# Transposing the normalised input column block by column block after all tiles, small loads on ScalarE's queue, padding rows, and one projection group a step earlier

**Trace summary.** The page is one execution under the profiler, slowest core; times in us unless marked ns, Lnnn a source line. Parts: engine busy times, 40 slices in busy tenths (PEclk is TensorE's granted clock), DMA queues, the critical chain, the costliest instruction groups (busy, mean ns, idle before and its releaser), DMA issues.

```text
span 1438.8 us, 18292 instructions
## 1 busy us (share of the span) xinstructions
PE 1311.8 (91%) x6926; PEld 520.0 (36%) x6926; DVE 456.1 (32%) x1217; ACT 261.2 (18%) x598; POOL 135.2 (9%) x182
## 2 busy tenths in 40 slices
PE   7999998988899999999989998997898988997893
PEld 4445545545233333333323332332232322332231
DVE  2024446536432231323322232321132322321232
ACT  2034444421011110101101011100010100110012
POOL 1000000045010100100101001010000110010000
PEclk9999998999899999999999999999999998998997
DMA  8131111045799999999999999999999999999973
GB/s 294 58 118 59 59 59 59 1 173 215 278 400 398 408 417 380 395 403 401 398 404 404 396 397 393 409 394 404 401 390 402 407 398 377 384 398 400 409 317 124
DMA packets 57271, 452.63 MB, mean 315 GB/s; under 512 B 10088, under 2 KB 10088, under 8 KB 24144
## 3 DMA queue, kind: packets, MB, share of 16 engines
q1 hardware_dynamic: 47360, 424.88, 72.9%
q0 software_dynamic: 6176, 16.79, 4.9%
q10 hardware_dynamic: 3600, 9.07, 1.7%
HBM read 438.24 MB, written 16.79 MB: 316 GB/s over the span
## 4 chain that ended last, share of the span: by engine, by line
PE 70%; DMA 25%; DVE 2%; ACT 1%; issue 1%; POOLq 0%; ACTq 0%; SPq 0%; DVEq 0%
PE bank L1406 23%; DMA ring<-in_w_gate_up_dram 23%; PE bank L1453 9%; PE bank L1430 8%; PE bank L1206 8%; PE bank L1288 4%; PE bank L1203 4%; PE bank L1468 4%; PE bank L1366 2%; PE bank L1226 1%; PE bank L1263 1%; PE bank L1245 1%; PE bank L1396 1%; PE bank L1436 1%; DMA h_rows<-ring 1%
## 5 line engine op out<-in xcount | busy, mean ns | idle before, releaser
L1406 PE MATMUL bank<-ring,big 128*64 128x512 f32 x2048 | 489.9, 623 | 63.3 <-DMA ring<-in_w_gate_up_dram 60.5
L1406 PEld LDWEIGHTS bank<-ring,big 128*64 128x64 f32 x2048 | 146.2, 141 | 342.8 <-issue 249.1
L1453 PE MATMUL bank<-ring,big 128*64 128x512 f32 x1024 | 236.3, 597 | 0.1
L1067 DVE TENSOR_SCALAR big<-bank 128x256 f32<-128x256 f32 x64 | 27.2, 424 | 376.6 <-PE bank L1406 376.6
L1453 PEld LDWEIGHTS bank<-ring,big 128*64 128x64 f32 x1024 | 69.3, 136 | 131.3 <-issue 124.7
L1430 PE MATMUL bank<-ring,big 128*32 128x512 f32 x1024 | 114.8, 601 | 0.0
L1206 PE MATMUL bank<-ring 128*128 128x512 f32 x256 | 112.3, 596 | 0.0
L691 ACT ACTIVATE big<-big 128x256 f32<-128x256 f32 x64 | 26.6, 416 | 367.8 <-DVE big L1067 367.8
L451 POOL TENSOR_TENSOR pausing<-onesrow 1x1 f32<-1x1 f32 x65 | 12.7, 196 | 848.9 <-PE bank L1366 572.0
L1103 DVE TENSOR_SCALAR big<-bank,gate 64x512 f32<-64x512 f32 x32 | 24.1, 752 | 189.8 <-PE bank L1453 189.8
L699 ACT COPY big<-bank 128x256 f32<-128x256 f32 x64 | 24.2, 377 | 283.8 <-PE bank L1436 283.8
(11 more groups left out here) (182 smaller groups left out, 1061.9 us busy)
## 6 DMA issues: line engine op xcount, KB each, us to landing
ring<-in_w_gate_up_dram SPq DMA_DIRECT2D x128, 2048.0 KB, 27.1
ring<-in_w_down_dram SPq DMA_DIRECT2D x64, 2048.0 KB, 25.2
ring<-in_w_in_dram SPq DMA_DIRECT2D x6, 2048.0 KB, 14.1
ring<-in_w_out_dram SPq DMA_DIRECT2D x2, 2048.0 KB, 8.2
ring<-in_x_dram SPq DMA_DIRECT2D x4, 512.0 KB, 5.7
ring<-negc_rows ACTq DMA_DIRECT2D x1, 2048.0 KB, 7.1
h_rows<-ring ACTq DMA_DIRECT2D x4, 512.0 KB, 4.2
acc_rows<-ring ACTq DMA_DIRECT2D x4, 512.0 KB, 10.4
```

The source lines that it names most:

```text
L1406: last = nc.tensor.matmul(sc_bank[p][h * PAIR:(h + 1) * PAIR, :], x[:, k, 0:PAIR], w[:, k % 2, q * 512:(q + 1) * 512], start=False, stop=( ...
L1453: last = nc.tensor.matmul(down_bank[half * PAIR:(half + 1) * PAIR, :], actT[:, q // 2, jj, (q % 2) * PAIR:(q % 2 + 1) * PAIR], w[:, q % 2, ...
```

**Starting point.**

| what | value |
|---|---|
| time, median of 3 runs | 1440.61 us (1438.9 to 1441.26) |
| the profiled execution's own time | 1440.61 us |
| its span | 1438.8 us |
| busy TensorE (matmul), VectorE, ScalarE, GpSimd | 1311.8, 456.1, 261.2, 135.2 us |
| chain that ended last: PE, DMA, DVE, ACT | 70%, 25%, 2%, 1% |
| memory traffic | 452.63 MB, 315 GB/s over the span |
| TensorE idle ahead of L1406, most of it behind expert weights | 63.3 us |
| TensorE busy, 0 to 17 us, by the profile of that stretch | 7.81 us |
| TensorE busy, 17 to 79 us | 61.98 us |
| TensorE busy, 210 to 246 us | 28.66 us |

**Computes.**

```python
def reference(x, attn_norm_g, w_in, b_forget, fox_out_g, sb_out_g, w_out, ffn_norm_g,
              w_router, b_router, w_gate_up, b_gate_up, w_down, b_down, final_norm_g):
    h = rmsnorm(x, attn_norm_g)                       # (1, 512, 1024)
    proj = h @ w_in                                   # [qA|kA|vA|forget|qB|kB|vB], 6 x 512 + 8 columns
    log_f = log_sigmoid(f_logit + b_forget)
    y_a = rmsnorm(forgetting_attention(q_a, k_a, v_a, log_f), fox_out_g)
    y_b = rmsnorm(stick_breaking_attention(q_b, k_b, v_b), sb_out_g)
    x = x + concatenate([y_a, y_b], axis=-1) @ w_out
    h2 = rmsnorm(x, ffn_norm_g).reshape(b * s, d)
    x = x + moe_ffn(h2, w_router, b_router, w_gate_up, b_gate_up, w_down, b_down).reshape(b, s, d)
    return rmsnorm(x, final_norm_g)
```

**Patch.** The four tiles are now normalised first. TensorE waits for all four and then makes 32 transposes in eight groups, one for each block of 128 columns, alternating between the two projection banks. ScalarE moves the even groups to `colsT` and VectorE the odd ones, each with one gain per partition. The small loads (gains, forget weights, biases) go from SyncE's queue, after four weight pieces, to ScalarE's, ahead of its first compute instruction. Two DRAM buffers get 128 more rows, which are filled with zeros from a scratch row block in the ring. The last projection group moves from attention step 16 to step 15. Left out below are the declarations of semaphores and the further places where a wait for `scattered` counts 16 more for the transfer that fills the padding rows.

```diff
@@ -55,8 +55,8 @@
             return ctx.enter_context(nc.semaphore(name))
 
 
-        h2_rows = nc.dram_tensor("h2_rows", [SEQ, D], F32, kind="Internal").ap()
-        acc_rows = nc.dram_tensor("acc_rows", [SEQ, D], F32, kind="Internal").ap()
+        h2_rows = nc.dram_tensor("h2_rows", [SEQ + P, D], F32, kind="Internal").ap()
+        acc_rows = nc.dram_tensor("acc_rows", [SEQ + P, D], F32, kind="Internal").ap()
         negc_rows = nc.dram_tensor("negc_rows", [HEADS, SEQ], F32, kind="Internal").ap()
 
 
...
@@ -319,15 +321,6 @@
             for t in range(NT):
                 sp.dma_start(xres[:, t, :], xv[:, t, :]).then_inc(x_in[t], 16)
             for n in range(MIX_PIECES):
-                if n == MIX_SLOTS:
-                    with nc.allow_non_contiguous_dma(reason="gains, one per partition"):
-                        sp.dma_start(w_f[:], w_in[:, OFF_F:OFF_F + HEADS].rearrange("(k p) c -> p k c", p=P)).then_inc(f_in, 16)
-                        sp.dma_start(bf_c[:], b_forget.rearrange("(h a) -> h a", a=1)).then_inc(f_in, 16)
-                        sp.dma_start(g_mix[:, 0:4], fox_out_g.rearrange("(k p) -> p k", p=P)).then_inc(mix_in, 16)
-                        sp.dma_start(g_mix[:, 4:8], sb_out_g.rearrange("(k p) -> p k", p=P)).then_inc(mix_in, 16)
-                        sp.dma_start(g_moe[:].rearrange("p (s r) -> p s r", r=2), ffn_norm_g.rearrange("(s p r) -> p s r", p=P, r=2)
-                                     ).then_inc(mix_in, 16)
-                    sp.dma_start(br_b[:], b_router.rearrange("(a h) -> a h", a=1).to_broadcast([P, NE])).then_inc(r_in, 16)
                 if n >= MIX_SLOTS:
                     sp.wait_ge(proj_done, 4 * (n - MIX_SLOTS + 1))
                 sp.dma_start(mix_tile(n), mix_source(n)).then_inc(mixed[n % MIX_SLOTS], 16)
...
@@ -412,6 +405,7 @@
                                                pattern=[[step, width]], channel_multiplier=mult)
 
             tri(ident[:], 0.0, 1.0, ALU.not_equal, -1, 1).then_inc(consts, 1)
+            nc.gpsimd.memset(zrow, 0.0).then_inc(zero_ok, 1)
             nc.gpsimd.memset(onescol[:], 1.0).then_inc(consts, 1)
             tri(identb[:], 0.0, 1.0, ALU.not_equal, -1, 1).then_inc(consts, 1)
             tri(mask_strict[:], 0.0, NEG, ALU.is_gt, -1, 1).then_inc(consts, 1)
...
@@ -433,6 +427,8 @@
                            allow_small_or_imprecise_dtypes=True).then_inc(consts, 1)
             nc.gpsimd.memset(item_b[:], -FAR).then_inc(consts, 1)
             nc.gpsimd.memset(pausing[:], 0.0).then_inc(paused, 1)
+            pool.wait_ge(zero_ok, 1)
+            pool.dma_start(acc_rows[SEQ:SEQ + P, :], zrow).then_inc(scattered, 16)
 
 
             for c in range(NPAIR):
...
@@ -477,6 +473,7 @@
             pool.wait_ge(bdown_ready, 1)
 
             pool.wait_ge(h2_out, 16 * NT)
+            pool.wait_ge(pads_out, 16)
             pool.wait_ge(idx_ready, 1)
             gather(idx[0], BLK)
             pool.wait_ge(count_ready, 1)
...
@@ -508,8 +505,7 @@
                     by_count(i + 2, gather, idx[(i + 2) % 4])
                 pool.wait_ge(y0_ready, i + 1)
                 pool.wait_ge(y1_ready, i + 1)
-                if i > 0:
-                    pool.wait_ge(scattered, i * 16)
+                pool.wait_ge(scattered, i * 16 + 16)
                 pause(1)
                 by_count(i, scatter, idx[i % 4])
 
...
@@ -556,6 +552,16 @@
             nc.scalar.preload_act_table_set("natural_log_exp_and_others")
             with nc.allow_non_contiguous_dma(reason="gains, one per partition"):
                 act.dma_start(g_attn[:], attn_norm_g.rearrange("(k p) -> p k", p=P)).then_inc(g_in, 16)
+                act.dma_start(g_mix[:, 0:4], fox_out_g.rearrange("(k p) -> p k", p=P)).then_inc(g_in, 16)
+                act.dma_start(g_mix[:, 4:8], sb_out_g.rearrange("(k p) -> p k", p=P)).then_inc(g_in, 16)
+                act.dma_start(g_moe[:].rearrange("p (s r) -> p s r", r=2), ffn_norm_g.rearrange("(s p r) -> p s r", p=P, r=2)
+                              ).then_inc(g_in, 16)
+                act.dma_start(w_f[:], w_in[:, OFF_F:OFF_F + HEADS].rearrange("(k p) c -> p k c", p=P)).then_inc(f_in, 16)
+                act.dma_start(bf_c[:], b_forget.rearrange("(h a) -> h a", a=1)).then_inc(f_in, 16)
+            act.dma_start(br_b[:], b_router.rearrange("(a h) -> a h", a=1).to_broadcast([P, NE])).then_inc(r_in, 16)
+            act.wait_ge(zero_ok, 1)
+            act.dma_start(h2_rows[SEQ:SEQ + P, :], zrow).then_inc(pads_out, 16)
+
 
             for t in range(NT):
                 act.wait_ge(x_in[t], 16)
...
@@ -563,6 +569,11 @@
                 root(t, 1)
 
 
+            act.wait_ge(g_in, 64)
+            for k in range(0, KD, 2):
+                act.wait_ge(tr_done, k + 1)
+                nc.scalar.activation(colsT[:, k, :], pj_bank[0][:, :], ACT.Copy, scale=g_attn[:, k:k + 1]
+                                     ).then_inc(tr_used_a, 1)
 
             def forget():
 
...
@@ -599,6 +610,9 @@
                 g, h, t = tile_of(u)
                 w = (t + 1) * P
                 act.wait_ge(score_done, u + 1)
+                if u == 0:
+                    act.wait_ge(pads_out, 16)
+                    act.wait_ge(scattered, 16)
                 if u >= 2:
                     act.wait_ge(arg_ready, u - 1)
                 link(nc.scalar.activation(wk[:, u % 2, 0:w], sc_bank[u % 2][:, 0:w], ACT.Abs))
...
@@ -637,11 +651,8 @@
             for n in range(NU // 2 + 3):
                 if 1 <= n <= 16:
                     prob(2 * n - 1)
-                if n < 15:
+                if n < 16:
                     read_proj(8 + n)
-                if n == 16:
-                    read_proj(23)
-                if n < 16:
                     soft(2 * n)
                     soft(2 * n + 1)
                     prob(2 * n)
...
@@ -791,24 +801,16 @@
                 dve.wait_ge(root_ready, rms_count[0])
                 link(nc.vector.reciprocal(rstd[:, c], rstd[:, c]))
 
-            def read_tr(t):
-                for hf in range(2):
-                    dve.wait_ge(tr_done, 2 * t + hf + 1)
-                    nc.vector.tensor_tensor(colsT[:, 4 * hf:4 * hf + 4, t * P:(t + 1) * P],
-                                            tr_bank[t % 2][hf][:, :].rearrange("p (k c) -> p k c", c=P),
-                                            g_attn[:, 4 * hf:4 * hf + 4].rearrange("p (k a) -> p k a", a=1)
-                                            .to_broadcast([P, 4, P]), ALU.mult).then_inc(tr_used, 1)
-
             for t in range(NT):
                 dve.wait_ge(ssx, t + 1)
                 rms(t, 1, D)
                 nc.vector.tensor_scalar(rows[:, t, :], xres[:, t, :], rstd[:, t:t + 1], None, ALU.mult
                                         ).then_inc(xn_ready, 1)
-                if t == 0:
-                    dve.wait_ge(g_in, 16)
-                else:
-                    read_tr(t - 1)
-            read_tr(NT - 1)
+            dve.wait_ge(g_in, 64)
+            for k in range(1, KD, 2):
+                dve.wait_ge(tr_done, k + 1)
+                nc.vector.tensor_scalar(colsT[:, k, :], pj_bank[1][:, :], g_attn[:, k:k + 1], None, ALU.mult
+                                        ).then_inc(tr_used_v, 1)
             def forget_z():
 
                 dve.wait_ge(f_in, 32)
...
@@ -888,7 +890,7 @@
                                                scalar=rstd[:, 4 + 4 * g + t:5 + 4 * g + t], in1=xres[:, t, c],
                                                op0=ALU.mult, op1=ALU.add).then_inc(x1_ready, 1)
 
-            dve.wait_ge(mix_in, 48)
+            dve.wait_ge(tr_done, KD)
             for n in range(NU // 2 + 3):
                 if n == 0:
                     forget_z()
...
@@ -1172,15 +1173,16 @@
         def _(pe):
             pe.wait_ge(consts, 1)
 
-            for t in range(NT):
-                pe.wait_ge(xn_ready, t + 1)
-                for hf in range(2):
-                    if t >= 2:
-                        pe.wait_ge(tr_used, 2 * t - 3 + hf)
-                    for k in range(4):
-                        last = nc.tensor.transpose(tr_bank[t % 2][hf][:, k * P:(k + 1) * P],
-                                                   rows[:, t, (4 * hf + k) * P:(4 * hf + k + 1) * P], ident[:])
-                    last.then_inc(tr_done, 1)
+            pe.wait_ge(xn_ready, NT)
+            for k in range(KD):
+                if k >= 2:
+                    pe.wait_ge(tr_used_a if k % 2 == 0 else tr_used_v, k // 2)
+                for t in range(NT):
+                    last = nc.tensor.transpose(pj_bank[k % 2][:, t * P:(t + 1) * P], rows[:, t, k * P:(k + 1) * P],
+                                               ident[:])
+                last.then_inc(tr_done, 1)
+            pe.wait_ge(tr_used_a, KD // 2)
+            pe.wait_ge(tr_used_v, KD // 2)
             def forget_logits():
                 pe.wait_ge(f_in, 32)
                 for k in range(KD):
...
@@ -1197,8 +1199,6 @@
```

(24 more changed lines are left out.)

**Outcome.** Change in run time: +1.1%.

The changed kernel took 1457.39 us (median of 4 runs, 1454.91 to 1458.19), the kernel before 1440.93 us (4 runs, 1438.9 to 1444.65): 1.0111 times the time of before, 95% interval 1.0092 to 1.013. That is 16.5 us slower. The forecast was 1446.3 us.

The account below looks back on a forecast made before the run. Up to the end of attention the kernel was taken as bound by TensorE and what feeds it. 1440.6 + 6.2 (later first projection) - 0.5 (moved group) = 1446.3 us, between 1443.2 and 1451.

Parts of the forecast that it names:

- ScalarE's issue: Prologue: seven more transfers issued by ScalarE ahead of its first square may cost it about 1 us.
- a case worth 3 us: Prologue: if issue of the narrow weight columns blocks as before, 3.76 us, the projection starts 3 us later still.
- The transposes: Before the first projection: 32 transposes in a row, 7.9 us, then a whole last eviction, about 0.75 us.
- The moved projection group: Attention steps 15 and 16: the last group, 7.0 us, moves into a 4.90 us wait; net gain 0.5 us.
- That a late start passes to the end: First projection to kernel end: nothing later has a fixed start, so a later first projection, +6.2 us, moves the end equally.
- The prediction's strongest other side: Moved projection saves the whole 4.90 us wait, rest of prologue costs 5: 1441 us; chances: faster 0.04, within 0.2% 0.12.

**Why the prediction was wrong: the issue of small loads was priced at a tenth of what it cost.**

The change made the kernel 16.5 us slower (1457.39 against 1440.93 us). The prediction said slower by 5.7 us, with a range up to 1451 us. The direction was right. The main cause of the loss is that the small loads, issued ahead of ScalarE's first compute instruction, held that engine until 15.20 us, where it had started at 4.43 us before. With the loads moved alone, in the kernel before, the time was 9.0 us longer. With all else of the change kept and the same loads issued behind the prologue's compute on the same queue, the changed kernel took 1447.6 us, where it had taken 1457.4 us.

**The step that failed: ScalarE's issue.** The prediction let ScalarE issue seven more transfers ahead of its first square, priced each of them by the one row of ScalarE's queue, 0.46 us for the gain load, and so put the cost at about 1 us. They cost 10.77 us. That row was of a transfer with an empty queue ahead of it. The trace of before had the price of the others, on SyncE's queue: 3.76 us for the narrow forget weights, which the prediction named as a case worth 3 us, and behind it 7.50 us for the forget bias, which it left out:

```profile
19.92 7.50 SPq L325 DMA_DIRECT2D bf_c<-in_b_forget_dram  x1
```

A row of the bias's kind should have been read as "it waits for what stands ahead of it in the queue". In the changed kernel the bias took 6.93 us to issue. With the bias placed ahead of the narrow weights (one run) it took 2.72 us, and the transfer of 512 KB that then stood behind them 5.30 instead of 0.45 us. Putting the narrow weights alone back on SyncE's queue brought the first square to 8.87 us. Over the whole execution ScalarE's queue carried 6528 packets instead of 3600, while its bytes rose from 9.07 to 9.65 MB, and the transfer engines were 0.91 busy in the first 17 us, which may be why the small packets drained slowly. That the number of packets waiting is what blocks the next issue fits all of these runs, but no run varied that number alone, and the depth at which it begins was not measured.

Behind this: the Trainium skill, "DMA: Bandwidth & Descriptors", section "Issuing engines are not separate DMA queues", says that transfers of all issuing engines run on the same 16 transfer engines, and that issuing from several saves only the issue time, "usually small relative to the DMA itself". The trace agrees with the first half: from 2.5 to 16 us of the changed kernel the packets of SyncE's, ScalarE's and GpSimd's queues took 82.4%, 10.7% and 9.5% of the time of the same 16 engines. On the second half it shows both sides. The issue of the gain load `g_moe` was 1.78 us of the 15.4 us to its landing, small as the section says. The issue of the bias, 32 bytes, took 6.93 us; no landing of it is recorded, but the compute that waited for the issue was on the critical path.

**The transposes: right in kind, a little too dear.** The prediction gave 32 transposes in a row and a whole last move 5.2 us more than before. Alone they delayed the first projection's start by 3.9 us (20.95 against 17.06 us) and the time by 4.0 us. The row and its last move took 7.87 us, not 8.85. The last normalised tile came 2.1 us earlier than before, since VectorE no longer moves transposed tiles between them; the prediction gave 1.1 us or somewhat more, and its sum about 1.5.

**The moved projection group: wrong sign.** The prediction moved the last projection group into a wait of 4.90 us ahead of the scores of step 15. It saw that the next step would then wait for the softplus and scan chain that the group used to cover, and that the work behind the old wait would run undisturbed, and took a net gain of 0.5 us. Both came: TensorE idled 5.94 us ahead of the scores of step 16, 1.04 us more than in the old wait, and the work behind the old place took 2.76 us instead of 4.26, 1.5 us less. What it put at nothing is the clock behind the new wait. The scores, value products and transposes there took 4.43 us at a granted clock of 0.51, the 1.2 GHz level, where they had taken 2.47 us at 1.00 before, right behind the projection group. These 1.96 us turn the gain into a loss: 1.04 + 1.96 - 1.5 is 1.5 us. With this part alone the kernel took 1.9 us more, and its first output projection started 1.57 us later, though the scores of step 16 started 0.7 us earlier.

The Trainium skill, "TensorE: Matmul & The Clock Gate", Part 1, describes a gate that passes half the clock pulses in its slower state. The trace agrees: the granted clock was 0.51 behind the waits and 1.00 without one.

**That a late start passes to the end: right, with a remainder.** The small loads, the transposes and the moved group alone cost 9.0, 4.0 and 1.9 us, 14.9 us together, of the 16.5 us. Part of the difference can be the spread of the kernel before, whose median was 1440.93 us beside the change and 1442.24 us beside these three. The padding was not run alone either. In the whole change ScalarE's first square started at 15.20 us and not at 12.93 us as with the loads alone. The padding transfer on ScalarE's queue took 0.45 us of this; most of the rest is the bias, with 6.93 us against 5.48. The other padding transfer, 512 KB on GpSimd's queue, was issued at 5.91 us and in flight then. That it slowed the queue is likely and not shown. In the whole change the first projection's result was moved 13.07 us later, which with the 1.5 us of the moved group is 14.6 us, and at the first gather of an expert's tokens the traces differ by 14.4 us (375.36 against 360.92 us). At the end it is 17.2 us. Between the two the distance of the gathers went up and down from 14.0 to 18.2 us, where TensorE waits for expert weights from memory. Runs of the kernel before alone spread over 1438.9 to 1444.65 us, so these last 2 to 3 us are not assigned to a cause.

**The prediction's strongest other side**, that the moved group saves the whole wait of 4.90 us and the kernel ends not slower, did not come near: the wait moved with the group.

**What to carry to other kernels.**

A transfer is issued by an instruction of some engine, and what stands behind it on that engine does not start until the issue is through (here the first square, at 15.20 instead of 4.43 us). Read the issue times in the queue's own rows of the timeline, and look at what stands ahead of a transfer with a long one, not at its size. Loads in pieces of 4 to 32 bytes that are needed late belong behind the compute of the engine that issues them, or on a queue whose engine has nothing to compute; here the same loads on the same queue cost 9.8 us less behind four squares and four moves. When a piece of TensorE work is moved into a wait, look for the wait that it had filled, and price the work behind the new wait at the lower clock (here 4.43 instead of 2.47 us).

**What the runs showed of the hardware that was not expected.**

The issue of one transfer of eight 4-byte values took 6.93 us behind the narrow weights and 2.72 us ahead of them, and a 512 KB transfer 5.30 us right behind them and 0.45 us where the bias had done the waiting. Without the narrow weights in that queue these were 2.89 and 0.94 us. A small load also lands late in such a queue: the gain load `g_moe` of 4 KB took 15.4 us from issue to landing on ScalarE's queue in the changed kernel and 3.4 us on SyncE's before, where it was issued at 28.80 us.
